# A three-layer network on one core: x loaded in four pieces, retention values with stationary weights, features turned among the last attention steps, tree levels moved by half a row

## The edit

- **Start.** x comes in four pieces of 256 columns, each ahead of the chunk of the same number. Eight keep_clock products run ahead of the first transposes and eight ahead of block 0. Features are turned two at a time: 0 and 1 first, the others ahead of output tile 2 of rows 0, 1, 2; `spread` moves to tile 2 of row 3. DVE makes chunk 0's low part; GpSimd makes the others and takes the row scales of x ahead of the small low part. ACT's squares move between its features.
- **Retention.** Values (128 keys x 64 columns) are the stationary operand and the weighted scores the moving one; the output of a pair is [64 columns of each head, tokens] in one bank, summed over k. ACT copies it out (`ret_out`), TensorE turns it back (`ret_back`: four transposes, for pairs 0 to 2 at steps 6, 10 and 14, for pair 3 behind fox's first scores) and ACT copies it to H.
- **Attention ends.** The first feature of even_y, odd_y and sec_y is turned at the last step + 2, the next two at the last step + 3 ahead of pair_back, one at (0, 2) of the output projection, two at (1, 0) and two at (2, 0). Feature and bank orders are FEATURE_ORDER and FEATURE_BANKS; the weight rows come in the order OUT_ROWS. keep_clock ahead of sec_y is gone. The odd layer's edits, left out below, are like the even layer's.
- **Tree.** Each level stands half a row to a row later (the hooks at the end of the diff). GpSimd multiplies the lower halves with k for levels 0 to 3, 5 and 6, between its low parts. The normalisation of sa moves from DVE's level 3 to its level 4, ACT's exps stand ahead of its squares, and all eight sa copies stand behind row 6 of hg_n.

```diff
@@ -47,6 +47,20 @@
...
 LATE_FIRST = (2, 3, 0, 1)
+FEATURE_BANKS = (6, 4, 5, 7)
+FEATURE_ORDER = {"even_y": (0, 1, 4, 5, 6, 7, 2, 3), "sec_y": (0, 1, 2, 3, 6, 7, 4, 5)}
+OUT_ROWS = {"even_out": (0, 2, 3, 1), "odd_out": (0, 1, 2, 3), "sec_out": (0, 1, 3, 2)}
+def feature_at(use, at):
+    return FEATURE_ORDER.get(use, range(NK))[at], FEATURE_BANKS[at % 4]
+def place_of(use, k):
+    return list(FEATURE_ORDER.get(use, range(NK))).index(k)
...
@@ -86,6 +100,7 @@
 W_HGO = 1
+KEYS_ASIDE = (0, 1, 2, 3, 5, 6)
...
@@ -408,11 +423,9 @@
...
             sp.dma_start(ID[:, :], c["identity"]).then_inc(sem("identity"), 16)
-            chunk(0, [(0, we[0:256, 0:512])])
-            sp.dma_start(X[:, :, 0:512], x[:, :, 0:512]).then_inc(sem("x_loaded0"), 16)
-            chunk(1, [(0, we[256:512, 0:512])])
-            sp.dma_start(X[:, :, 512:D], x[:, :, 512:D]).then_inc(sem("x_loaded1"), 16)
-            for r in range(2, R):
+            for r in range(R):
+                sp.dma_start(X[:, :, 256 * r:256 * r + 256], x[:, :, 256 * r:256 * r + 256]).then_inc(
+                    sem(f"x_loaded{r}"), 16)
...
@@ -530,9 +544,10 @@
...
             pool.wait_ge(sem("half_ready"), 1)
-            split(0, 1)
+            pool.wait_ge(split_ready, 1)
+            split(0, 1, range(1, R))
+            rstd("even")
             small_split(0)
-            rstd("even")
...
@@ -687,12 +702,37 @@
...
             load(G_M[:, :, :], c["tree_masks"], "sec_tables")
-            split(CH["sa_n"] + 2 * R, 1)
-            split(CH["hg_n"] + R, 1, range(2))
+            def tree_keys(l):
+                def low_half(ap):
+                    return ap.rearrange("p h (n s) -> p (h n) s", s=2 * HALVES[l])[:, :, 0:HALVES[l]]
+                pool.wait_ge(sem("hg_exp"), l + 1)
+                low = low_half(G_E[:, l % 2])
+                nc.gpsimd.tensor_tensor(low, low, low_half(G_F[:, 4:8, :]), ALU.mult).then_inc(sem("hg_keys"), 1)
+            def beside_split(name, r, *levels):
+                for l in levels:
+                    tree_keys(l)
+                split(CH[name] + R + r // R * R, 1, range(r % R, r % R + 1))
+            beside_split("sa_n", 4)
+            beside_split("sa_n", 5, 0)
+            beside_split("sa_n", 6, 1)
+            beside_split("sa_n", 7)
+            beside_split("hg_n", 0, 2)
+            beside_split("hg_n", 1, 3)
...
             power(RS[:, 0:56], SS[:, 0:56]).then_inc(sem("rstd_sa"), 1)
-            split(CH["hg_n"] + R, 1, range(2, R))
-            split(CH["hg_n"] + 2 * R, 1)
+            beside_split("hg_n", 2)
+            beside_split("hg_n", 3)
+            beside_split("hg_n", 4, 5)
+            beside_split("hg_n", 5)
+            beside_split("hg_n", 6, 6)
+            beside_split("hg_n", 7)
...
@@ -849,16 +890,22 @@
             act.dma_start(GROW[:, :], w["even_norm_g"][0].rearrange("(k p) -> k p", p=P)).then_inc(sem("first_gain"), 16)
-            split(0, 1, range(1))
+            act.wait_ge(sem("half_ready"), 1)
+            nc.scalar.activation(PMAX[:, 0, 0:1], HALF[:, 0:1], ACT.Identity)
             act.wait_ge(sem("first_gain_taken"), 1)
-            features("even", G_EVEN, range(4))
-            split(0, 1, range(1, 2))
+            features("even", G_EVEN, range(2))
+            split(0, 1, range(2))
+            features("even", G_EVEN, range(2, 4))
+            split(0, 1, range(2, 3))
             features("even", G_EVEN, range(4, 6))
-            split(0, 1, range(2, 3))
-            features("even", G_EVEN, range(6, 8))
-            for t in range(NT):
+            for r in range(R):
+                act.wait_ge(sem(f"x_loaded{r}"), 16)
+            for t in range(2):
...
             split(0, 1, range(3, 4))
+            features("even", G_EVEN, range(6, 8))
+            for t in range(2, NT):
+                square("even", t, X[:, t, :], E_V[:, t, :])
...
@@ -887,10 +934,14 @@
...
                 act.wait_ge(sem("ret_used"), 4 * p + 4)
-                nc.scalar.activation(H[:, :, 512 + P * p:512 + P * p + P].rearrange("p t (h d) -> p h t d", d=HD),
-                                     PS[:, 6 + p % 2, :].rearrange("p (h t d) -> p h t d", h=2, t=4),
+                nc.scalar.activation(A_PT[:, p % 2, 0, :], PS[:, 6 + p % 2, :], ACT.Copy).then_inc(sem("ret_out"), 1)
+                act.wait_ge(sem("ret_back"), p + 1)
+                nc.scalar.activation(H[:, :, 512 + P * p:512 + P * p + P],
+                                     PS[:, 6 + p % 2, :].rearrange("p (t c) -> p t c", c=P),
...
             for s in range(FOX_UNITS + 3):
+                if s == FOX_UNITS + 2:
+                    features("even_y", G_GN, range(1))
...
@@ -1022,12 +1075,14 @@
...
             for s in range(SEC_FIRST, SEC_FIRST + MEM_UNITS + SA_UNITS + 3):
+                if s == SEC_FIRST + MEM_UNITS + SA_UNITS + 2:
+                    features("sec_y", G_HG, range(1))
...
                         nc.scalar.activation(G_F[:, h, :], PS[:, 4 + h, :], ACT.Square).then_inc(sem("hg_squared"), 1)
-            features("sec_y", G_HG)
+            features("sec_y", G_HG, range(1, NK))
...
@@ -1164,7 +1220,10 @@
...
             v.tensor_copy(GAIN[:, G_EVEN, :], PS[:, 7, 0:NK]).then_inc(sem("first_gain_taken"), 1)
-            features("even", G_EVEN)
+            features("even", G_EVEN, range(2))
+            dve.wait_ge(high_ready, 1)
+            v.tensor_tensor(WL[:, 0], RAW[:, 0], WH[:, 0].bitcast(f32), ALU.subtract).then_inc(split_ready, 1)
+            features("even", G_EVEN, range(2, NK))
...
@@ -1228,9 +1287,12 @@
...
                                 per_head(RSUM[:, :]), ALU.mult).then_inc(sem("pair_done"), 1)
-            dve.wait_ge(sem("ret_taken"), 4)
             for s in range(FOX_UNITS + 4):
+                if s == FOX_UNITS + 3:
+                    features("even_y", G_GN, range(2))
                 pair_step(0, FOX_UNITS, s, fox_pair)
+                if s == 0:
+                    dve.wait_ge(sem("ret_taken"), 4)
...
@@ -1474,8 +1538,10 @@
...
                 lo, up = halves(G_E[:, l % 2], s)
-                v.tensor_tensor(up, up, halves(G_F[:, 0:4, :], s)[1], ALU.mult)
-                v.tensor_tensor(lo, lo, halves(G_F[:, 4:8, :], s)[0], ALU.mult).then_inc(sem("hg_mixed"), 1)
+                one = v.tensor_tensor(up, up, halves(G_F[:, 0:4, :], s)[1], ALU.mult)
+                if l not in KEYS_ASIDE:
+                    one = v.tensor_tensor(lo, lo, halves(G_F[:, 4:8, :], s)[0], ALU.mult)
+                one.then_inc(sem("hg_mixed"), 1)
...
@@ -1630,27 +1698,27 @@
...
                         mm(PS[:, bank, :], ZERO[:, 0:P], ZERO[:, :], start=True, stop=True, skip_group_check=True)
-            def bank_taken(use, k):
-
-                pairs = {"even_y": 4, "odd_y": 20, "sec_y": 24}
-                if use in pairs:
-                    if k < 2:
-                        pe.wait_ge(sem("pair_pt_b") if k else sem("pair_pt"), 4 * pairs[use])
-                    else:
-                        pe.wait_ge(sem("pair_done"), pairs[use] + k - 3)
+            def bank_taken(use, at):
+                pairs = {"even_y": 4, "odd_y": 20, "sec_y": 24}[use]
+                if at in (1, 2):
+                    pe.wait_ge(sem("pair_pt") if at == 1 else sem("pair_pt_b"), 4 * pairs)
+                else:
+                    pe.wait_ge(sem("pair_done"), pairs if at else pairs - 1)
...
                 src = X if use in ("even", "odd", "sec", "ffn") else H
-                for k in ks:
+                for at in ks:
+                    k, bank = feature_at(use, at)
                     if use == "even":
-                        pe.wait_ge(sem(f"x_loaded{k // 4}"), 16)
+                        pe.wait_ge(sem(f"x_loaded{k // 2}"), 16)
...
                         pe.wait_ge(bank_free, 4 + OUT[columns] + (8 if k >= 4 else 4))
-                    if use in ("even_y", "odd_y", "sec_y") and k < 4:
-                        bank_taken(use, k)
-                    elif AT[use] + k >= 4:
-                        pe.wait_ge(act_low, AT[use] + k - 3)
+                    if use in ("even_y", "odd_y", "sec_y") and at < 4:
+                        bank_taken(use, at)
+                    elif AT[use] + at >= 4:
+                        pe.wait_ge(act_low, AT[use] + at - 3)
@@ -1661,14 +1729,14 @@
...
@@ -1676,8 +1744,15 @@
             def out_and_turn(name, use, nxt):
-                block_products(CH[name], OUT[name], True, use)
-                block_products(CH[name] + R, OUT[name] + 4, True, use,
+                def beside_turn(r, at):
+                    if (r, at) == (0, 2):
+                        features(use, range(3, 4))
+                    if r in (1, 2) and at == 0:
+                        features(use, range(2 * r + 2, 2 * r + 4))
+                block_products(CH[name], OUT[name], True, use, between=beside_turn, rows=OUT_ROWS[name])
+                block_products(CH[name] + R, OUT[name] + 4, True, use, rows=OUT_ROWS[name],
...
@@ -1798,18 +1873,20 @@
```

(68 more changed lines are left out.)

73 lines of the change are left out of this document (44 added, 29 removed).

## The program it belongs to

```
even:  u = rms_norm(x) @ w_in -> q,k,v (8 heads of 64, "fox"), forget logits, q,k,v (8 heads, retention), z
       fox:  softmax(q k^T/8 + c_i - c_j, causal) @ v,   c = cumsum(log_sigmoid(f))
       retention:  ((q k^T/8) * decay(i-j)) @ v, then a group norm of each head, * gn_g
       x += (concat(fox, retention) * silu(z)) @ w_out
odd:   NSA attention (compressed, selected, window branches, 16 heads, 4 groups), * silu(z), @ w_out
sec:   u = rmsnorm(x) @ w_in ->
       hg:   4 heads of 128, gated linear recurrence
             A[t,s] = sum_k q[t,k] * exp(b[t,k] - b[s,k]) * k[s,k],  s <= t,  b = cumsum(log f)
             o = A @ v + state;  rmsnorm(o) * silu(g)
       sa:   index scores, top 256 keys, softmax attention, 4 heads of 64 (normed q and k)
       mem:  softmax attention to 256 memory rows (normed q and k)
       x += concat(hg, sa, mem) @ w_out;   x += (silu(h @ a) * (h @ b)) @ w_ffn_out,  h = rmsnorm(x)
```

## Where the time went without the edit

| | us |
|---|---|
| median of 3 runs | 1466.04 (1464.92 to 1466.94) |
| the profiled execution | 1466.22 |
| its span in the trace | 1464.4 |
| TensorE busy | 1404.9 (96%) |
| VectorE, ScalarE, GpSimd busy | 593.2, 611.8, 626.4 |
| mean granted TensorE clock | 0.988 of full |

### Profiler output for the unedited kernel

The page is one execution under the profiler, slowest core; times in us unless marked ns, Lnnn a source line. Parts: engine busy times, 40 slices in busy tenths (PEclk is TensorE's granted clock), DMA queues, the critical chain, the costliest instruction groups (busy, mean ns, idle before and its releaser), DMA issues.

```text
span 1464.4 us, 19696 instructions
## 1 busy us (share of the span) xinstructions
PE 1404.9 (96%) x7313; PEld 1102.1 (75%) x7313; DVE 593.2 (41%) x1130; ACT 611.8 (42%) x1155; POOL 626.4 (43%) x345
## 2 busy tenths in 40 slices
PE   6999999999999999999999998898999999999999
PEld 5787887678778786666786687785788888888887
DVE  1104103732362244777343777978322332332000
ACT  4212222734123237888353665356343443443110
POOL 2763543564346523332335662520134444434441
PEclk9999999999999998999999999999999999999999
DMA  7553532012225420112123231102022323233230
GB/s 197 118 99 90 115 102 77 2 38 86 81 79 171 116 72 1 34 41 81 58 72 132 73 108 57 59 8 108 30 87 86 100 86 100 90 96 93 94 115 29
DMA packets 78399, 120.25 MB, mean 82 GB/s; under 512 B 8448, under 2 KB 41392, under 8 KB 77936
## 3 DMA queue, kind: packets, MB, share of 16 engines
q1 hardware_dynamic: 76096, 114.21, 26.9%
q0 software_dynamic: 2208, 4.98, 1.2%
q10 hardware_dynamic: 16, 0.00, 0.0%
HBM read 114.95 MB, written 4.19 MB: 81 GB/s over the span
## 4 chain that ended last, share of the span: by engine, by line
PE 77%; issue 8%; POOL 5%; DVE 3%; ACT 3%; DMA 2%; DVEq 1%; POOLq 1%; SPq 0%; ACTq 0%
PE psum L1685 20%; PE psum L1687 20%; PE psum L1686 20%; POOL weight_low L495 4%; PE psum L1734 3%; PE psum L1717 3%; PE psum L1697 3%; PE psum L1664 1%; PE psum L1845 1%; PE psum L2048 1%; PE psum L2024 1%; PE psum L1832 1%; ACT pair_probs L785 1%; POOL rstd L519 1%; DVEq L1412 1%
## 5 line engine op out<-in xcount | busy, mean ns | idle before, releaser
L495 POOL TENSOR_TENSOR weight_low<-weight_raw,weight_high 128x1024 fp32r<-128x1024 f32 x188 | 459.3, 2447 | 612.9 <-ACT weight_high L715 312.8
L1685 PE MATMUL psum<-act_ring,weight_high 128*128 128x512 f32 x704 | 282.8, 402 | 0.4 <-issue 0.4
L1687 PE MATMUL psum<-act_ring,weight_low 128*128 128x512 f32 x704 | 277.5, 394 | 0.0
L1686 PE MATMUL psum<-act_ring,weight_high 128*128 128x512 f32 x704 | 277.2, 394 | 0.0
L715 ACT ACTIVATE weight_high<-weight_raw 128x1024 fp32r<-128x1024 f32 x104 | 109.9, 1060 | 387.8 <-PE psum L1687 378.8
L1685 PE MATMUL psum<-weight_high,act_ring 128*128 128x512 f32 x480 | 193.4, 403 | 2.9 <-DVE odd_k L1292 2.3
L1687 PE MATMUL psum<-weight_high,act_ring 128*128 128x512 f32 x480 | 190.2, 396 | 0.0
L1686 PE MATMUL psum<-weight_low,act_ring 128*128 128x512 f32 x480 | 190.1, 396 | 0.0
L1685 PEld LDWEIGHTS psum<-act_ring,weight_high 128*128 128x128 f32 x704 | 132.6, 188 | 35.8 <-issue 5.2
L1687 PEld LDWEIGHTS psum<-act_ring,weight_low 128*128 128x128 f32 x704 | 132.4, 188 | 33.9
L1686 PEld LDWEIGHTS psum<-act_ring,weight_high 128*128 128x128 f32 x704 | 132.6, 188 | 30.7
(11 more groups left out here) (357 smaller groups left out, 2115.7 us busy)
## 6 DMA issues: line engine op xcount, KB each, us to landing
weight_raw<-in_w_ffn_in SPq DMA_DIRECT2D x88, 256.0 KB
weight_raw<-in_even_w_in SPq DMA_DIRECT2D x32, 512.0 KB
weight_raw<-in_w_in SPq DMA_DIRECT2D x24, 512.0 KB
weight_raw<-in_w_ffn_out SPq DMA_DIRECT2D x22, 512.0 KB
weight_raw<-in_odd_w_in SPq DMA_DIRECT2D x20, 512.0 KB
weight_raw<-in_even_w_out SPq DMA_DIRECT2D x8, 512.0 KB
weight_raw<-in_odd_w_in SPq DMA_DIRECT2D x16, 256.0 KB
weight_raw<-in_odd_w_out SPq DMA_DIRECT2D x8, 512.0 KB
```

Source lines behind the costliest of these rows:

```text
L495: nc.gpsimd.tensor_tensor(WL[:, r], RAW[:, r], WH[:, r].bitcast(f32), ALU.subtract).then_inc(split_ready, 1)
L1685: mm(bank, hi_l, hi_r, start=start, stop=False, skip_group_check=True)
L1686: mm(bank, hi_l, lo_r, start=False, stop=False, skip_group_check=True)
L1687: return mm(bank, lo_l, hi_r, start=False, stop=stop, skip_group_check=True)
```

## On the chip

Change in run time: -1.6%.

The changed kernel takes 1441.95 us (median of four runs, 1439.17 to 1443.28) where the one before takes 1465.55 beside it: ratio 0.9835, 95% interval 0.9818 to 0.9853. The forecast was 1442. The time is met, but not by the forecast's own sum: two of its terms are 1.5 and 1.7 us too large and one is 1.75 too small.

The account below looks back on a forecast made before the run. TensorE, busy 96% of 1464.4 us, was taken as the bound, its waits and half clocks as the winnable time. Start -6.5, retention -6.5, attention ends -6.4 and tree -4.8 sum to -24.2: 1466.0 to 1442, range 1437 to 1447.

Parts of the forecast that it names:

- A: Start: first product at 12.8 us, 1.3 earlier, and block 1 at 40.6 instead of 47.1; -6.5 us, bounds -4 and -9.
- B: Retention's values: a pair takes 6.1 instead of 8.04 us, +1.5 ahead of fox attention; together -6.5, bounds -3 and -8.5.
- C: Three attention ends, gaps filled with features: even_y -2.0, odd_y -1.5, sec_y -2.9; sum -6.4 us, bounds -3 and -8.
- D: Decay tree: -14.4 of waits and half clocks, +7.9 for four new waits, +1.7 half clock; -4.8 us, bounds +2 and -12.
- No half clock: At the start: the half clock behind a 5.68 us stretch of little TensorE work is gone, 1.8 us.
- VectorE's round trip: In retention: VectorE's weighting (1.22 us at its widest) stands between scores two steps apart; handoffs of 0.4 on it were a bound.
- rival 3: Retention: the heads don't run side by side, a pair takes 8.1 us, no gain and +1.5 ahead of fox; 1450, chance 0.08.
- The price at fox: Ahead of fox attention's first exp: the fourth pair's four transposes and second copy (0.44 + 0.60, two handoffs) cost +1.5 us.
- GpSimd's gate: In even_y: the feature at place 3 still wants GpSimd's gates, with waits for h_tokens of 0.9 us at most.
- Rival 1: GpSimd and VectorE mostly miss each other: D is -12, A -7.5, no tree wait over 1 us; 1434, chance 0.20.
- Rival 2: Gains are passed on to other engines: A -4, retention -3.5, C -4, D nothing; 1454, chance 0.17.
- Rival 4: Slower: GpSimd becomes the tree's clock, products wait for low parts, +25 us at five levels; 1472, chance 0.04.

Follow-up runs that it names:

- ret_before: The changed kernel with retention's values of before put back (160 records with 64 columns moving, one ScalarE copy, no turn back): 1445.58 us, ratio 0.9865 to the kernel before.
- keys_dve: The changed kernel with all the tree's lower-half multiplies on VectorE again, the later places of the levels kept: 1442.35 us, ratio 0.9836 to the kernel before.
- start_before: The changed kernel with everything the change does up to block 1 put back (x in two halves again): 1448.29 us, ratio 0.9877 to the kernel before.

## Afterwards

### Why the prediction came out right

**The time is right because errors cancel.** Against the landmarks the terms were off by -1.75 (A), +1.5 (B), -0.7 (C, of which even_y and odd_y 0.2 and 0.3, sec_y 0.2), +1.7 (D), the longer half clock at fox took about 0.9 and the shorter one in the odd layer gave 1.3, which no term had. (They add up to 0.35, the stretches to 0.55.) The forecast's own range, 1437 to 1447, was wide enough for that; the agreement to 0.1 us says nothing of the steps.

**A, mechanism right, first term wrong.** x's first piece was priced by the piece of weights that was in use at 7.75. That piece had the 1 MB of x issued right behind it. By 7.75 the engines had moved 158 GB/s x 7.75 us = 1.2 MB, more than twice the piece, so 7.75 was the time of a shared load. In the changed kernel 0.9 MB had moved (161 GB/s) when x's piece was in use at 5.48, and the weights behind it served at 7.85. That what stands behind a piece sets its time is read from these two traces; no run varied it alone. The first product came at 10.26 instead of 12.8. The rest stood: block 0 without a gap, the spread on time, and block 1 waiting for GpSimd's low part. "No half clock" was half right: 3.4 us of it in this trace, none in six of nine. In those six block 1 starts at 37.2 to 37.4, so without it A is about -9.8, and the term was short by 3.3.

**B, the mis-sized term.** The values were forecast at .90, .69, .48 and .26, and the steps take 1.00, 0.80, 0.58 and 0.44: 0.5 more a pair. The nearest row gives 0.43 for a step of 256 columns, four steps in one run; here a step of 256 stands alone and takes 0.58 (230.25 to 230.84), and the other widths too are 0.10 to 0.18 above the forecast. Why a step alone costs more was not taken apart. TensorE bounds a pair (6.59), not VectorE's round trip: the wait for VectorE is 0.2 a pair. The heads do run side by side, so rival 3 is out. The price at fox was right (+1.4 by the landmark, for 1.5). Part B as a whole is -5.0 (ret_before), in this trace less still, since 6.8 us of half clock follow its wait.

**C, right in each place** (-2.2, -1.4 to -1.9 at equal half clock, -3.1 for -2.0, -1.5, -2.9). GpSimd's gate still ends a wait of 1.3 in even_y, as forecast.

**D, right waits, and one more.** Forecast were 2.1 at level 0, 2.6 at level 2, 1.0 at level 5 and 2.2 at sa_turn. Found are 2.2 at level 0, 1.8 for a bank that ScalarE had not emptied and 0.25 for the key at level 2, 1.4 at level 5, and 1.5 with 0.5 more at sa_turn. One half clock is left, as forecast. The forecast's cause at level 2, a key behind a low part, is right, and it is what sets the tree's length ("The same tree"); of its 2.6 us 1.7 to 1.8 stand at level 2 in six other traces, and here the stop for the bank lies in front of it. The idle times add up to 7.7, close to the 7.9 forecast. What was mis-sized is their price: a record's duration runs 0.16 us past the start of the next one, so each of the seven waits costs 0.16 more than its idle time, 8.8 in all, and about 0.8 more lies in shorter gaps. That makes the 1.7. And level 0's wait was right by luck: it depends on which of two instructions starts first, and the order of the code doesn't fix that. What the keys on GpSimd are worth depends on it too. keys_dve's tree takes 108.5, as the changed kernel's; but its subtraction went first, as in start_before's and ret_before's trees, and against those 105.5 the keys on GpSimd save 3.0. No trace with the later places has all keys on VectorE and the subtraction second.

**The other rivals.** Rival 1 (the engines miss each other): its tree, -12 with no wait over 1 us, is in no trace. start_before's and ret_before's trees come nearest, -6 instead of -3, but one meeting only fell the other way there, and waits of 1.7 and 1.5 us stay at levels 2 and 5. Rival 2 did not show: each part gave more than its price there (A -4, B -3.5, C -4, D nothing). Rival 4 did not show: no product waited for a low part beside a level.
